# Attention logits from 64-row products on unpadded queries, and a second search count on ScalarE

## The diff under test

The products of keys and queries take 64 rows each: eight per step instead of four, of 128 columns instead of 256, alternating between the two halves of the rows and the two banks. The heads then lie in another order in the probabilities, which the products with the values follow. The padded copy of the queries goes away with its two tiles. The absolute value of the queries, which bounds the logits, is taken by a bit mask on pairs of bfloat16 instead of a multiply and a maximum. Counts 5 and 11 of each search go to ScalarE, where before it was count 8 alone. The planner gets 0.66 for `lg` where it had 0.87 and 0.33 for `ab` where it had 0.66, and so lays out the order anew.

```diff
             needs = [('short', p), ('bias', p)]
         if p >= 2:
             needs.append(('lg', LG_LAST[p - 2]))
-        add(('qc', p), BOTH, {'ACT': 1.1, 'DVE': 0.5}, ra - 60, [('qe', m, j // 4) for m in range(4)] +
-            ([('lg', LG_LAST[p - 2])] if p >= 2 else []))
-        add(('ab', p), ('DVE',), 0.66, ra - 40, [('qe', m, j // 4) for m in range(4)] + [('vx', 16), ('kt', 3, 4)] +
+        add(('ab', p), ('DVE',), 0.33, ra - 40, [('qe', m, j // 4) for m in range(4)] + [('vx', 16), ('kt', 3, 4)] +
             ([('bd', p - 1)] if p else []))
         add(('bd', p), ('PE',), 0.22, ra - 40, [('ab', p), ('kc',)], banks=one)
         add(('bm', p), ('DVE',), 0.17, ra - 40, [('bd', p)], frees=[('bd', p)])
         add(('fin', p), ('DVE',), 0.2 + (S + PAD) * 0.00052, rc, needs + [('bm', p)])
         for c in range(j + 2):
-            needs = [('fin', p), ('qc', p), ('kte', 3, 4), ('kte', 2, 4), ('kte', 1, 4), ('kte', 0, 4)] if c == 0 else [('lg', g - 1)]
+            needs = [('fin', p), ('kte', 3, 4), ('kte', 2, 4), ('kte', 1, 4), ('kte', 0, 4)] if c == 0 else [('lg', g - 1)]
             if c == 0 and g:
                 needs.append(('lg', g - 1))
-            add(('lg', g), ('PE',), 0.87, ra, needs, banks=[(0, 1), (2, 3)])
+            add(('lg', g), ('PE',), 0.66, ra, needs, banks=[(0, 1), (2, 3)])
             needs = [('lg', g)] + ([('ex', g - 1)] if g else [('cr', 16), ('xn', 16), ('vmm', 16)]) + ([('vl', 'a', g - 3)] if g >= 3 else [])
             add(('ex', g), ('ACT',), 0.98, ra, needs, frees=[('lg', g)])
             needs = [('ex', g)] + ([('vl', 'a', g - 1)] if g else [('one',)] + [('vxe', i) for i in range(17)])
...
         first = g - (j + 2)
         add(('nm', p), ('DVE',), 0.95, ra - 60, [('vl', 'a', g - 1)] + ([('ot', p - 2)] if p >= 2 else []), frees=[('vl', 'a', first)])
         add(('ot', p), ('PE',), 0.22, ra - 60, [('nm', p)], banks=one)
-        add(('oc', p), BOTH, out_h, ra - 60, [('ot', p), ('ab', p), ('qc', p)], frees=[('ot', p)])
+        add(('oc', p), BOTH, out_h, ra - 60, [('ot', p), ('ab', p)], frees=[('ot', p)])
     for i in range(N_CONV):
         add(('cv', i), ('POOL',), 0.72, -1000, [('cv', i - 8)] if i >= 8 else [('xn', 16)], at=CV_FROM + CV_EVERY * i, lag=4.0)
     add(('gw',), ('POOL',), 4.0, -500, [('sd', SC_LAST[NT - 1])])
...
 
 
 ACT_COUNT = 0.0
-ACT_N = (8,)
+ACT_N = (5, 11)
 EARLY = -175
 SCORE_LEAD, SEARCH_LEAD = 60.0, 60.0
 GEN_RANK = -140
...
                 c = key[1]
                 done(w, 'vx', c)
                 copy(out=vx4[:, c, :, 0:64], in_=v3(banks[BANKS_OF[('vx', c)][0]], 64)).then_inc(t_.sem, 1)
-            elif kind == 'qc':
-                p = key[1]
-                j = ORDER[p]
-                for m in range(4):
-                    done(w, 'qe', m, j // 4)
-                w.wait_ge(s_set, 7)
-                if p >= 2:
-                    done(w, 'lg', LG_LAST[p - 2])
-                for hp in range(2):
-                    dst = qpad[p % 2].rearrange("p (m two) n -> p m two n", two=2)[64 * hp:64 * hp + 64, :, hp, :]
-                    last = copy(out=dst, in_=attnT[64 * hp:64 * hp + 64, :, 128 * j:128 * (j + 1)])
-                last.then_inc(t_.sem, 1)
             else:
                 p = key[1]
                 j = ORDER[p]
                 done(w, 'ot', p)
                 done(w, 'ab', p)
-                done(w, 'qc', p)
                 copy(out=attnT[:, :, 128 * j:128 * (j + 1)],
                      in_=v3(banks_bf[BANKS_OF[('ot', p)][0]][:, 0:512], 128)).then_inc(t_.sem, 1)
 
...
                                       apply_absolute_value=True).then_inc(bounded.sem, 1)
                 elif kind == 'kc':
                     done(w, 'kx', 3)
-                    w.wait_ge(s_set, 7)
+                    w.wait_ge(s_set, 5)
                     for hp in range(2):
                         dst = kmaxc.rearrange("p (m two) -> p m two", two=2)[64 * hp:64 * hp + 64, :, hp]
                         last = dve.tensor_scalar(out=dst, in0=kraw[64 * hp:64 * hp + 64], scalar1=1.02 / 32768, scalar2=None,
...
                     else:
                         done(w, 'bd', p - 1)
                     qt = attnT[:, :, 128 * j:128 * (j + 1)]
-                    dve.scalar_tensor_tensor(out=absq, in0=qt, scalar=-1.0, in1=qt, op0=ALU.mult,
-                                             op1=ALU.max).then_inc(bounded.sem, 1)
+                    dve.tensor_scalar(out=absq.bitcast(I32), in0=qt.bitcast(I32), scalar1=0x7FFF7FFF, scalar2=None,
+                                      op0=ALU.bitwise_and).then_inc(bounded.sem, 1)
                 elif kind == 'bm':
                     p = key[1]
                     done(w, 'bd', p)
...
                     done(w, *LAST_CT[p])
                     done(w, 'bias', p)
                     done(w, 'bm', p)
-                    w.wait_ge(s_set, 7)
+                    w.wait_ge(s_set, 5)
                     if p in (1, 2):
                         done(w, 'pad', p)
                     if p >= 2:
...
                     p, c = STEPS[g]
                     if c == 0:
                         done(w, 'fin', p)
-                        done(w, 'qc', p)
+                        for m in range(4):
+                            done(w, 'qe', m, ORDER[p] // 4)
                     if g == 0:
-                        w.wait_ge(s_set, 7)
+                        w.wait_ge(s_set, 5)
                         for m in range(4):
                             for i in range(5):
                                 done(w, 'kte', m, i)
...
                     rep = mk_ap(neg_id, 0, [[pstep(neg_id), 128], [0, 4], [1, 128]])
                     for bk in (b0, b1):
                         pe.matmul(banks[bk], lhsT=mb2[p % 2][:, 128 * c:128 * c + 128], rhs=rep, start=True, stop=False)
+                    q0 = 128 * ORDER[p]
                     for m in range(4):
-                        o = banks[(b0, b1)[m // 2]][:, 256 * (m % 2):256 * (m % 2) + 256]
-                        last = pe.matmul(o, lhsT=kT[:, m, 128 * c:128 * c + 128], rhs=qpad[p % 2][:, 2 * m:2 * m + 2, :],
-                                         start=False, stop=(m % 2 == 1))
+                        for hp, bk in ((0, b0), (1, b1)):
+                            r0 = 64 * hp
+                            last = pe.matmul(banks[bk][:, 128 * m:128 * m + 128],
+                                             lhsT=kT[r0:r0 + 64, m, 128 * c:128 * c + 128],
+                                             rhs=attnT[r0:r0 + 64, m, q0:q0 + 128], start=False, stop=(m == 3))
                     last.then_inc(filled.sem, 1)
                 elif kind == 'vl':
                     g = key[2]
...
                         claim(key)
                     for h in range(8):
                         o = banks[4 + h // 4][:, 65 * (h % 4):65 * (h % 4) + 65]
-                        last = pe.matmul(o, lhsT=pT[g % 3][:, h, :], rhs=vx[:, c, 65 * h:65 * h + 65],
+                        last = pe.matmul(o, lhsT=pT[g % 3][:, 4 * (h % 2) + h // 2, :], rhs=vx[:, c, 65 * h:65 * h + 65],
                                          start=(c == 0 and h % 4 == 0), stop=(c == last_c and h % 4 == 3))
                     last.then_inc(value.sem, 1)
                 elif kind == 'ot':
...
```

More of the change, by code:

```diff
@@ L477, in build @@
         wslab = carve_at('R2', off_slab, BF16, [P, KC, 512])
-        off_qpad = (cursor['R2'] + 63) // 64 * 64
-        qpad = [carve('R2', BF16, [P, 8, 128]) for _ in range(2)]
         junk1 = carve('R2', BF16, [P, T])
@@ L611, in build @@
         prep, diag, moved = Tally(sem("s_prepared")), Tally(sem("s_diag")), Tally(sem("s_moved"))
-        OUTS = ('ut', 'cn', 'dt', 'po', 'ike', 'iqe', 'qe', 'kte', 'vxe', 'oc', 'qc')
+        OUTS = ('ut', 'cn', 'dt', 'po', 'ike', 'iqe', 'qe', 'kte', 'vxe', 'oc')
         tally_of, ON = {}, {}
@@ L691, in pool_front @@
             pool.memset(scoreA[:, 0:PAD], -BIG).then_inc(s_set, 1)
-            for i in range(2):
-                pool.memset(qpad[i], 0.0).then_inc(s_set, 1)
             pool.memset(kmaxc, 0.0).then_inc(s_set, 1)
```

## The program it belongs to

```python
rel = jax.nn.relu(jnp.einsum('bqhd,bsd->bqhs', qi, ik))
score = jnp.einsum('bqhs,bqh->bqs', rel, qw)              # indexer score
score = jnp.where(admissible[None], score, -jnp.inf)
_, sel = lax.top_k(score, k_top)                          # k_top = 256
...
logits = jnp.einsum('bqhc,bqkc->bqhk', qa, c_sel) * ATTN_SCALE
logits = jnp.where(valid[:, :, None, :], logits, -jnp.inf)
p = jax.nn.softmax(logits, axis=-1)
o = ...   # p times the values, 8 heads of 64
```

## Baseline

| | |
|---|---|
| time, median of 3 runs | 1267.94 us (1265.62 to 1268.15) |
| span of the profiled execution, slowest core | 1271.6 us (cores 1251.4 to 1271.6) |
| busy over the span: TensorE, VectorE, ScalarE, GpSimd | 75%, 57%, 51%, 34% |
| exponentials of the logits, L933 | 152, mean 1024 ns; ScalarE idle before them 53.0 us, 49.4 of it until L1248 |
| products with the values, L1264 | 1216; TensorE idle before them 35.4 us, 33.1 of it until L933 |
| counts on ScalarE, L945 | 15, one for each search; 521 to 2016 ns, median 1268 ns |
| copies of the queries on ScalarE, L859 | 32, 602 to 620 ns |
| last logits product of the attention, and first gate product | about 622 us and 634.48 us into the span |

### One profiled run, no edit

The page is one execution under the profiler, slowest core; times in us unless marked ns, Lnnn a source line. Parts: engine busy times, 40 slices in busy tenths (PEclk is TensorE's granted clock), DMA queues, the critical chain, the costliest instruction groups (busy, mean ns, idle before and its releaser), DMA issues.

```text
span 1271.6 us, 21890 instructions; the slowest of 8 cores (1251.4 to 1271.6 us)
## 1 busy us (share of the span) xinstructions
PE 959.3 (75%) x7007; PEld 519.1 (41%) x7007; DVE 727.2 (57%) x1189; ACT 653.3 (51%) x981; POOL 438.0 (34%) x792
## 2 busy tenths in 40 slices
PE   2799968888898888888499999897366887787000
PEld 2565422233333444445244444353254665565000
DVE  3671488888888988875233344356612332333685
ACT  2784767778877787777322222373132433333333
POOL 2100746655444555666200000021042443342032
PEclk9899986678877898889699999998668898999555
DMA  9739899999999999986663300481259799996894
GB/s 191 173 69 107 98 107 113 107 106 109 110 107 107 105 109 102 109 88 67 107 96 34 33 1 1 118 244 71 76 156 319 245 328 306 328 318 247 261 344 196
DMA packets 67720, 188.02 MB, mean 148 GB/s; under 512 B 11384, under 2 KB 23928, under 8 KB 61456
## 3 DMA queue, kind: packets, MB, share of 16 engines
q0 software_dynamic: 44720, 87.38, 50.3%
q1 hardware_dynamic: 18272, 86.57, 21.8%
q10 hardware_dynamic: 4608, 12.58, 2.5%
HBM read 223.51 MB, written 88.08 MB: 245 GB/s over the span
## 4 chain that ended last, share of the span: by engine, by line
PE 52%; DMA 16%; issue 10%; ACT 9%; DVE 7%; POOL 3%; SPq 1%; ACTq 0%; POOLq 0%; DVEq 0%
DMA R<-u_rows,R 9%; PE ps L1219 7%; PE pd L1335 4%; PE ps L1335 4%; DMA R<-y_rows 4%; ACT R L933 4%; PE pd L1207 4%; PE pd L1809 4%; PE pd L1245 4%; PE pd L1248 3%; PE ps L1826 3%; PE pd L1687 3%; PE pd L1264 2%; PE pd L1324 2%; PE pd L1329 2%
## 5 line engine op out<-in xcount | busy, mean ns | idle before, releaser
L1042 DVE TENSOR_SCALAR_CACHE_REDUCE R<-R 128x1936 bf16<-128x1936 f32 (+12 forms) x225 | 312.3, 1426 | 56.5 <-POOL R L766 48.1
L933 ACT ACTIVATE R<-pd 128x1024 bf16<-128x1024 f32 x152 | 153.9, 1024 | 53.0 <-PE pd L1248 49.4
L914 ACT ACTIVATE R<-pd 128x800 bf16<-128x800 f32 (+14 forms) x176 | 142.9, 839 | 48.0 <-PE pd L1207 47.6
L1219 PE MATMUL ps<-R 128*128 128x400 bf16 (+14 forms) x352 | 123.7, 456 | 20.7 <-ACT R L914 18.9
L1923 DVE COPY R<-ps 128x512 f32<-128x512 f32 x64 | 44.2, 690 | 130.4 <-PE ps L1826 130.2
L759 POOL TENSOR_SCALAR R<-R 128x1 f32<-128x1 f32 x225 | 72.9, 324 | 116.4 <-DVE R L1042 114.1
L1809 PE MATMUL pd<-R 128*128 128x192 bf16 x1024 | 104.5, 260 | 6.9 <-issue 6.1
L766 POOL TENSOR_SCALAR R<-R 128x1 f32<-128x1 f32 x240 | 95.2, 397 | 39.8 <-POOL R L759 35.9
L1354 DVE TENSOR_TENSOR R<-R,pd 128x512 f32<-128x512 f32 x64 | 43.9, 687 | 109.8 <-ACT R L1344 77.3
L1809 PEld LDWEIGHTS pd<-R 128*128 128x128 bf16 x1024 | 91.8, 104 | 30.6 <-issue 23.8
L1245 PE MATMUL pd<-R 128*128 128x512 bf16 x304 | 97.0, 403 | 7.1 <-DVE R L1057 6.7
(11 more groups left out here) (248 smaller groups left out, 1655.7 us busy)
## 6 DMA issues: line engine op xcount, KB each, us to landing
R<-expert_bf SPq DMA_DIRECT2D x32, 1024.0 KB, 10.5
R<-x SPq DMA_DIRECT2D x32, 512.0 KB, 7.1
expert_bf<-w_eg POOLq DMA_DIRECT2D x32, 512.0 KB, 11.7
expert_bf<-w_eu POOLq DMA_DIRECT2D x32, 512.0 KB, 11.5
expert_bf<-w_ed POOLq DMA_DIRECT2D x32, 512.0 KB, 11.9
R<-expert_bf SPq DMA_DIRECT2D x32, 512.0 KB, 11.2
R<-y_rows SPq DMA_DIRECT2D x16, 1024.0 KB, 30.0
out<-R ACTq DMA_DIRECT2D x16, 512.0 KB, 10.8
```

The source lines that it names most:

```text
L914: act.activation(out=rbuf[n % 3][:, :, 0:c1 - c0], in_=src[:, :, 0:c1 - c0], func=AF.Relu).then_inc(relu.sem, 1)
L933: act.activation(out=pT[g % 3], in_=v3(doubles[BANKS_OF[('lg', g)][0] // 2][:, 0:1024], 128), func=AF.Exp, scale=ATTN_SCALE).then_inc(expe ...
L1042: dve.tensor_scalar(out=junk2[p % 2][:, 0:S], in0=score3[p % 3][:, PAD:PAD + S], scalar1=mids[:, n - 1:n], scalar2=None, op0=ALU.is_ge, op ...
L1219: last = pe.matmul(banks[SUM][:, 0:c1 - c0], lhsT=diag2[p % 2][:, h, :], rhs=rbuf[n % 3][:, i, 0:c1 - c0], start=(h == 0), stop=(h == 7))
```

## A guess before measuring

The prediction took TensorE, VectorE and ScalarE as nearly full in the attention, with a ring through exponentials and logits setting the pace. About half of 38 us saved on TensorE, 18 us, was to come through: 1250 us, range 1236 to 1266 us.

## Timing with the edit

The edit cost 1.4% of the run time.

The changed kernel is slower: the ratio to the kernel before is 1.0143, with a 95% interval of 1.0114 to 1.0171, some 18 us. (The median of all its four runs, 1297.32 us, lies above that because two of them fell in a slower state of the chip; the other two took 1286.27 and 1286.36 us.) The prediction was 1250 us.

The account below looks back on a forecast made before the run.

Parts of the forecast that it names:

- 64-row products on different rows run side by side: Key products in the attention: 64-row pairs overlap as 32-row ones do, half the column time, some 38 us of TensorE.
- each step becomes 0.2 us shorter: Logits step in the attention: about 0.2 us less at full clock, 0.25 us at the granted one.
- about 18 us come through: Whole attention stretch: about half of the 38 us of TensorE time shows in the end time, 18 us.
- The way to a slower kernel that was named: Eight short products bound by weight loads and issue: 26 us more TensorE, about 15 us showing, 1283 us; slower 0.12.
- 0.2 us for each of 76 pairs: Exponential, value product and logits ring in pure attention: shrinks about 0.2 us per two steps, 16 us over 76 pairs.
- the 0.46 us that ScalarE waits: Same ring: two exponentials take 2.15 us, then ScalarE waits 0.46 us for logits, so two steps take 2.61 us.
- VectorE loses 20.8 us: Counts in the attention: VectorE loses one of its 15, 20.8 us, besides some 5 us of absolute values.
- ScalarE gains about 19 us of counts: ScalarE in the attention: loses about 17 us of copies, gains about 19 us of counts, becomes the next limit.
- each count on ScalarE holds up an exponential for up to 2 us: ScalarE in the attention: each count delays an exponential up to 2 us, given as a reason for less than 38 us.
- halving the gain: Attention stretch: with ScalarE the next limit and counts delaying exponentials, about half of the 38 us comes through, 18 us.

## Looking back

### Why the prediction was wrong

**The main cause.** Three things that move the time are mixed in the change. The 64-row products, with the copies of the queries gone, do bring time, but two others take more than that: two counts of each search on ScalarE, and a new order of the whole attention stretch, which the planner lays out because its input changed. Neither loss has a term of its own in the forecast. One path from the kernel before to the changed one, each line a kernel that was run:

| | ratio to before | 95% interval | last exponential ends, mean of 8 cores |
|---|---|---|---|
| before | 1 | | 622.4 us |
| with the 64-row products and the bit mask, every engine in its old order | 0.9944 | 0.9912 to 0.9977 | 613.6 us |
| the same work in the changed kernel's order | 1.0045 | 1.0007 to 1.0084 | 625.6 us |
| and counts 5 and 11 on ScalarE instead of 8, in that order: the changed kernel | 1.0143 | 1.0114 to 1.0171 | 631.4 us |

The products and the mask give 0.6% (the products without the mask 1.1%, ratio 0.9886), the order takes 1.0%, and the counts take 1.0%. The intervals of neighbouring lines do not overlap, so each step is shown on this path. In microseconds that is about 7 won, 13 lost and 12 lost, 18 lost in all.

Two things limit how the loss can be shared out. On another path, with the counts moved first and in place in the old order, the counts take 2.2% (0.9886 to 1.0104), and the new order and the mask together only 0.4% more (to 1.0143), which the intervals do not tell from nothing. And the last line rests on two executions (1286.27 and 1286.36 us), in which the slowest core lay about 20 us above the mean, where 10 to 12 us was usual in the other lines. By the mean of the eight cores the three steps are 10 us won, 13 lost and 7 lost, which fits the ends of the last exponential: 9 won, 12 lost, 6 lost.

**The products: right in kind, too large in size.** The forecast was that 64-row products on different rows run side by side, that each step becomes 0.2 us shorter, and that with the fewer counts and absolute values on VectorE about 18 us come through. They do run side by side: the key products fell from 95.5 to 64.9 us busy, and in the old order, with the copies left out, they brought 1.1%, some 14 us, or 7 us together with the mask. How the 14 us divide between shorter products and ScalarE's copies, 32 of about 0.61 us, was not measured. The 0.2 us a step was too much: the step from its first mask product to its last key product fell from 1.03 to 0.93 us, as the first 64-row weights are loaded only when the 128-row products before them are nearly through, at 0.52 us instead of 0.21 us. The way to a slower kernel that was named, short products that do not overlap and take 26 us more of TensorE, did not happen. Two small slips in the sum change little: 0.2 us for each of 76 pairs is 15 us and not 16 us, and the 0.46 us that ScalarE waits stand ahead of the two exponentials of 2.15 us, not behind them.

**The counts: the step that failed.** The prediction took the counts as busy time: VectorE loses 20.8 us of it, and ScalarE gains about 19 us of counts for about 17 us of copies and stays as full as it was. It did say that each count on ScalarE holds up an exponential for up to 2 us, but it gave that no term of its own beyond halving the gain, and nothing for the search that waits. The busy times came out so (VectorE 312.3 to 292.8 us for the counts, ScalarE 653.3 to 653.0 us in all; the copies were 32 of about 0.61 us, 19.6 us rather than 17 us). But a search is a chain in which each count needs the threshold of the last, and ScalarE takes its work in order, with exponentials of 1.02 us and counts of up to 2.0 us in it. A count moved there stands in line behind exponentials, and the next exponential stands in line behind it. GpSimd, which takes the threshold on from each count, waited 29.7 us for counts on ScalarE where it had waited 15.8 us, and VectorE, with fewer counts to make, sat idle 86.5 us for that step where it had sat idle 48.1 us. With the order held fixed the same move cost 2.2% in the old order (0.9886 to 1.0104) and 1.0% in the changed kernel's own. That the counts cost is shown by these pairs. That the cost comes by VectorE's wait is not: in the changed kernel laid out with 0.87 for the logits, at 1.0001, VectorE waits 89.7 us for the same step, and what is shorter there is ScalarE's idle time ahead of the exponentials, 51.5 us against 62.2 us.

**The order: a step that was missing.** The prediction never asked what the planner would do with its new input. The kernel before with no instruction changed, only laid out with 0.66 for the logits, had a ratio of 1.0109. Whether 0.66 is a bad number is less clear. It gave the slower order in the kernel before (1.0109 against 1) and in the changed kernel (1.0143 against 1.0001), but with the 64-row products and count 8 alone the planner's order stood at 1.0019 with 0.66 and at 1.0027 with 0.87. So the number given does not by itself bring back the old order's time. Four orders laid out for the 64-row products, at 1.0001, 1.0019, 1.0027 and 1.0143, all missed the 0.9944 that the same products and mask had in the old one with count 8 on ScalarE. Order and counts also act on each other: in orders laid out with 0.87, one for each choice of counts, the two counts show no cost (1.0001 with them, 1.0027 without). So "the counts cost 1.0%" holds for the changed kernel's order, not for every order.

**What stays open.** Which places in the new order do the harm was not found. The wait of VectorE for the threshold step is 22.1 us longer in the changed kernel's order than in the old one with the same work (69.8 against 47.7 us), which says where it shows and not why the planner put it so. The last exponential ends 9.0 us later in the changed kernel as a mean of the cores, and their mean span is about 9 us longer, while the slowest core is 18 us longer: why the slowest core fell so far behind the others in these two executions was not found. The clock granted to TensorE fell along with the waiting, from a mean of 0.854 with the products and mask in the old order to 0.850 in the new order and 0.847 in the changed kernel, and to 0.836 with the counts moved in the old order. How much of each loss is the wait and how much the lower clock was not separated.

### What to carry to other kernels

When a planner or scheduler lays out the work from assumed durations, a change of any of them can change the whole order: hold the old order and move only the new instructions first, and price the new order as a change of its own, here 1.1% between two orders of the kernel before and 1.4% between two of the changed kernel. When engines are nearly full together, a piece of a serial chain moved to a less busy engine should be priced by the line that it joins there, not by the busy time that it frees. And a product on a part of the rows can gain less than its columns say when products on all rows stand before it: here 0.10 us a step, not 0.2 us.

### What the runs showed of the hardware

Going from 128-row to 64-row products came with a wait: the weight load unit sat idle 0.42 us ahead of the first 64-row load, which began 0.52 us after the first mask product, where a 128-row load had begun 0.21 us after it. No run took this wait away alone, so its share in the end time is not measured. The absolute value of 128x512 bfloat16 took 0.68 us on VectorE as a multiply and maximum, and 0.28 us as a bit mask on half as many 32-bit words.
